# Scaling keys on VectorE ahead of a convolution, in two blocks of a transformer kernel

## The diff under test

In block one, the scaling of the third key tile moves from behind `conv(l, 4)`, `silu(l, 3)` and `keys_out(l, 1)` to ahead of them. In block two, the scaling of the first two key tiles moves from behind `conv(l, 9)` and `silu(l, 8)` to ahead of them. Nothing is added or left out.

```diff
                 silu(l, 2)
                 keys_out(l, 0)
                 queries(l, 2)
+                keys(l, 2)
                 conv(l, 4)
                 silu(l, 3)
                 keys_out(l, 1)
-                keys(l, 2)
                 queries(l, 3)
                 conv(l, 5)
                 silu(l, 4)
@@
                     tt(vb[:, t, :, :], by_heads(bank[:, :]), bc(sm[:, 11, t, :], P), ALU.mult).then_inc(*free)
+                scale_keys(l, 0)
+                scale_keys(l, 1)
                 conv(l, 9)
                 silu(l, 8)
-                scale_keys(l, 0)
-                scale_keys(l, 1)
                 scale_keys(l, 2)
                 scale_keys(l, 3)
                 decay_args(l, 0)
```

## What the kernel has to compute

```python
# block one, per layer: the recurrent mixer's inputs, and the attention's keys
qk = silu(causal_depthwise_conv(concat([mq, mk]), m_conv_w[l], m_conv_b[l]))
kv = (rms_norm(c_kv, kv_gain) @ w_ukv).reshape(B, S, A_HEADS, A_NOPE + A_V_DIM)
k = concat([k_nope, broadcast(k_rope)], axis=-1)
k = rms_norm(k, kh_gain)          # a factor for each token and head
# block two, per layer: keys of unit length for each token and head
def l2norm(x):
    return x * lax.rsqrt(jnp.sum(x * x, axis=-1, keepdims=True) + NORM_EPS)
```

## Baseline

| what | value |
|---|---|
| time, median of 3 (lowest to highest) | 2043.91 us (2043.87 to 2045.6) |
| profiled execution, time / span | 2042.86 us / 2041.0 us |
| TensorE busy | 1903.3 us (93%) |
| VectorE busy | 789.5 us (39%) |
| ScalarE busy | 460.6 us (23%) |
| GpSimd busy | 431.1 us (21%) |
| mean granted TensorE clock | 0.96 of full |
| share of TensorE in the chain that ended last | 87% |
| share of VectorE in that chain | 5% |
| VectorE idle ahead of `conv(l, 4)`, block one, first layer | 4.56 us |
| VectorE idle ahead of `conv(l, 9)`, block two, each layer | 4.23 us |

### Its profile

The page is one execution under the profiler, slowest core; times in us unless marked ns, Lnnn a source line. Parts: engine busy times, 40 slices in busy tenths (PEclk is TensorE's granted clock), DMA queues, the critical chain, the costliest instruction groups (busy, mean ns, idle before and its releaser), DMA issues.

```text
span 2041.0 us, 24822 instructions
## 1 busy us (share of the span) xinstructions
PE 1903.3 (93%) x9590; PEld 1130.8 (55%) x9590; DVE 789.5 (39%) x1981; ACT 460.6 (23%) x1245; POOL 431.1 (21%) x463
## 2 busy tenths in 40 slices
PE   7999897999996999998889999699999989999997
PEld 4566555555553556555544555354568645456773
DVE  2735336221213553535411121234557242355644
ACT  3333210111112333221111111121222112122221
POOL 0101311434332000320333433000141000013300
PEclk9999897999997999988899999899999999998999
DMA  5121065999963022037799995212021021200201
GB/s 221 36 86 42 0 278 202 416 410 373 370 257 148 34 78 83 1 128 280 276 423 373 388 397 211 115 42 83 31 73 42 34 93 42 83 31 32 83 1 42
DMA packets 52821, 323.33 MB, mean 158 GB/s; under 512 B 20876, under 2 KB 22188, under 8 KB 29920
## 3 DMA queue, kind: packets, MB, share of 16 engines
q1 hardware_dynamic: 33344, 292.28, 36.2%
q0 software_dynamic: 19360, 29.45, 4.0%
HBM read 404.21 MB, written 30.93 MB: 213 GB/s over the span
## 4 chain that ended last, share of the span: by engine, by line
PE 87%; DVE 5%; DMA 4%; ACT 1%; issue 1%; POOL 0%; SPq 0%; POOLq 0%; DVEq 0%; ACTq 0%
PE bank L934 15%; PE bank L564 14%; PE bank L2201 11%; PE bank L2187 9%; PE bank L952 8%; PE bank L576 4%; PE bank L2375 3%; PE bank L2366 3%; DMA b_nat<-xn_rows,b_rows_ix 2%; PE bank L550 2%; PE bank L916 2%; PE bank L2172 2%; PE bank L2164 1%; PE bank L922 1%; PE bank L651 1%
## 5 line engine op out<-in xcount | busy, mean ns | idle before, releaser
L934 PE MATMUL bank<-b_arena,b_nat 128*64 128x256 f32 x3008 | 344.9, 382 | 3.7 <-DVE b_nat L1414 3.7
L564 PE MATMUL bank<-b_arena 128*128 128x512 f32 (+2 forms) x768 | 307.6, 555 | 3.5 <-issue 2.2
L934 PEld LDWEIGHTS bank<-b_arena,b_nat 128*64 128x64 f32 x3008 | 218.6, 138 | 153.2 <-issue 59.9
L1414 DVE TENSOR_TENSOR b_nat<-bank,b_prm 128x512 f32<-128x512 f32 x94 | 65.1, 692 | 437.6 <-PE bank L916 437.5
L2201 PE MATMUL bank<-b_actT,b_ring 128*128 128x512 f32 x512 | 224.0, 594 | 0.0
L564 PEld LDWEIGHTS bank<-b_arena 128*128 128x128 f32 x768 | 144.8, 193 | 137.7 <-issue 107.8
L952 PE MATMUL bank<-b_arena,b_ebuf 128*64 128x512 f32 x752 | 184.6, 612 | 1.9 <-ACT b_ebuf L1255 1.9
L2187 PE MATMUL bank<-b_ring,b_actT 128*128 128x384 f32 (+1 forms) x512 | 177.0, 504 | 8.2 <-DVE b_actT L3078 8.2
L1387 POOL DMA_INDIRECT y_rows<-b_va,b_rows_ix x94 | 95.5, 1016 | 313.3 <-ACT b_va L1263 305.5
L2201 PEld LDWEIGHTS bank<-b_actT,b_ring 128*128 128x128 f32 x512 | 96.0, 190 | 114.9 <-issue 113.8
L2187 PEld LDWEIGHTS bank<-b_ring,b_actT 128*128 128x128 f32 x512 | 98.8, 196 | 79.1 <-issue 33.4
(11 more groups left out here) (368 smaller groups left out, 2457.9 us busy)
## 6 DMA issues: line engine op xcount, KB each, us to landing
b_arena<-in_w SPq DMA_DIRECT2D x64, 2048.0 KB, 11.2
b_arena<-in_w SPq DMA_DIRECT2D x64, 1024.0 KB, 9.1
b_ring<-in_w_t SPq DMA_DIRECT2D x8, 2048.0 KB, 8.4
b_arena<-in_w SPq DMA_DIRECT2D x8, 1536.0 KB, 8.9
b_ring<-in_w_n2b SPq DMA_DIRECT2D x6, 1536.0 KB, 6.9
b_arena<-in_w_out SPq DMA_DIRECT2D x4, 2048.0 KB, 7.4
b_arena<-y_rows SPq DMA_DIRECT2D x8, 1024.0 KB, 7.9
b_ring<-in_w_out SPq DMA_DIRECT2D x4, 2048.0 KB, 7.8
```

The source lines that it names most:

```text
L564: ins = pe.matmul(bank[:, 0:width], actT[:, k, tok(i)], w[:, k, :], start=k == 0, stop=k == KD - 1)
L934: ins = pe.matmul(psum[2 + b % 2][f * CAP:(f + 1) * CAP, 0:256], xgT[:, b % 2, k % 4, k // 4, :], w[:, k, f, :], start=k == 0, stop=k == K ...
L1414: return dve.tensor_tensor(out, a, b, op)
```

## Expected

The prediction took TensorE to bound the kernel in both stretches, idle there only for VectorE's key scaling. Idle time of 14.9 us plus 7.6 us of slow clock gave 22.5 us, less 1.5 us for new waits: 2023 us, from 2018 to 2030.

## On the chip

Run time went down by 1.0%.

| | before | after |
|---|---|---|
| time, median of 5 (lowest to highest) | 2043.91 us (2043.48 to 2045.96) | 2024.33 us (2020.11 to 2024.95) |
| span of the profiled execution | 2041.0 us | 2022.8 us |
| mean granted TensorE clock | 0.96 | 0.961 |

The ratio is 0.9897, 95% interval 0.9886 to 0.9908: the change is faster by 19.6 us of the medians, by 21 us of the ratio (0.0103 × 2043.9).

A forecast was written before the change was run, and what follows sets the result against it.

The forecast's parts named there:

- The scaling can run early and does not hold up the convolution: Both blocks, VectorE: factors ready at 87.7 and 1463.9 us, then over 2 us idle before the chunk's first tap.
- the feared way to a slower kernel: Early scaling delays convolution, banks free later, chain 1 to 2 us later a layer: 2049 us; slower by over 0.2%: 0.02.
- All of the idle time goes: TensorE's waits on key scaling, 3.0 us per layer in block one, 4.5 us in block two, vanish: 14.9 us.
- A second term: Half-clock stretches after the waits go: about 1.6 us per block-one layer, 1.6 and 2.8 us in block two, 7.6 us.
- 1.5 us taken off for small new waits: Chain from squares of keys 2 and 3 to masked matrices moves up about 5 us against TensorE's 6 to 7.

## Looking back

### Why the prediction was right, and where a term was off

The main cause of the measured outcome is this. In four places, one in each layer of each block, TensorE stood waiting for VectorE to scale keys (3.0 us in each layer of block one, for a bank that the scaling frees, and 4.46 us in each layer of block two, for the scaled keys themselves), and VectorE did the scaling only after a convolution that itself waited for TensorE's chunk. With the scaling ahead of the convolution all four waits, 14.9 us, are gone from the trace, and with them 6.7 us that TensorE's work around and behind them had taken longer, mostly at 1.2 GHz. About 3.5 us of this were lost again further on, so that the span fell by 18.2 us. The kernel went from 2043.91 to 2024.33 us, ratio 0.9897 (0.9886 to 0.9908).

*The scaling can run early and does not hold up the convolution.* Right. VectorE starts both convolutions when ScalarE's first tap arrives, with 1.09 us and 3.03 us of idle time ahead of them, where it had 4.56 and 4.23 us. So the feared way to a slower kernel, that the early scaling waits for its factors and holds up the convolution, did not come about: in block one VectorE did wait 2.38 us for the factors, until 87.55 us, and still was done before the tap. No new wait for a convolution's bank appeared, and with the scaling of block one moved alone the kernel took 0.9962 (0.9949 to 0.9975) of before, with that of block two alone 0.9927 (0.9902 to 0.9951): 7.8 and 14.9 us, together what both give as far as these intervals can tell.

*All of the idle time goes.* Right: 14.9 us of waits before, none on these lines after.

*A second term: after each wait the clock sits at 0.50, and without the waits that stretch goes, 7.6 us.* The mechanism was right for three of the four places; for the fourth the trace was read wrongly. With the order of before kept and the waits filled with unneeded products of nearly their length, so that TensorE had little idle time left, the granted clock stayed at 1.00 there and the kernel took 0.9961 (0.9948 to 0.9973) of before: 8.0 us (5.5 to 10.6) from TensorE's activity alone, of which 5.4 us are found in the trace at these places. With the whole change the measured terms are 2.0, 0.3, 1.7 and 2.8 us, 6.7 us in all. The mis-sized one is the second layer of block one, which the prediction put at 1.6 us like the first: the trace of before has no slow stretch there, its sixteen matmul records behind the wait took 7.03 us against 7.94 us in the first layer, and the granted clock was 1.00. With block two's part alone moved, the same place did run slowly. A 3.0 us wait was followed by the lower clock in three of the four cases traced, a 4.46 us wait in all four. The clock after a 3.0 us wait is thus partly chance, and a term read from one trace is one draw of it.

The Trainium skill, "TensorE: Matmul & The Clock Gate", section "What's actually happening", says that idle time takes the array's clock from the higher level to the lower one, and that the monitor which decides this runs free of the kernel's start, so that the moment of the change varies. By that rule one 3.0 us wait may lower the clock and the next not, and the traces agree, with the second layer at full and at half clock in two kernels that are the same up to there.

*1.5 us taken off for small new waits, since the chain from ScalarE's squares of keys over the decays to the masked matrices moves up by only 5 us.* About right. TensorE now waits 0.27 and 0.29 us for the second masked matrix, and its lead over the kernel before shrinks by 0.5 us in each layer there, 1.0 us in all. The chain's slack was just used up, as read.

*Not foreseen:* 1.57 us lost at the query sums in the first layer of block two, where a stretch at half clock lasted longer than before. The stretch from the query sums (one-column products that add up the squares of the queries) to the inverse levels takes 44.1 to 44.2 or 45.8 us in a layer: 44.2 and 45.8 us in the kernel before, 45.8 and 44.2 us with only block one's key scaling moved, 44.1 and 44.1 us with only block two's. Both traces of the whole change have 45.8 us in both layers. No run shows that the order of work brings this about, and none rules it out. Another 0.9 us were lost in small pieces elsewhere.

*The sum.* The prediction's 14.9 + 7.6 - 1.5 = 21.0 us stands against 19.6 us of the medians, 21 us of the ratio and 18.2 us of the two traced spans. That it came so near is in part luck: the second term was 0.9 us too large, the new waits cost 0.5 us less, 2.5 us of losses were not foreseen, and single executions of the kernel after lie up to 4.8 us apart (2020.11 to 2024.95 us).

### What to carry to other kernels

When an engine's program puts short ready work behind work that waits for the bounding engine, look whether the bounding engine waits for the short work in turn: the price is then the whole chain between, here 0.6 to 0.7 us of scaling behind 3 us of taps and SiLU product, and in block one 1 us of copies as well. Count the clock with the wait: idle stretches of TensorE of 3.0 and 4.46 us cost here up to 2.8 us more behind them, those of 3.0 us in three of four cases only, so give that term a range and not a value. And where an early chain gains less than TensorE, read its slack: it sets the next wait.

### What the runs showed of the hardware that was not expected

TensorE's clock also fell where it was not shown idle. The query sums, in block two, are products with a single column (32 matmul records), and during them or within 1 us of their end the granted clock sank to 0.50 with the engine shown busy all the time. It did so in both layers of all seven traces, with the change and without it. Windows of the kernel before (query sums from 1504.42 to 1508.10 us) and of the kernel after (from 1491.32 to 1495.50 us), first layer of block two:

```profile
1508.00:1510.00 2.00, 2.00 (x15) 2.00 (x16) 0.86 (x2) 0.00 (x0) 0.82 (x1) 0.76 0.04 8
1510.00:1512.00 2.00, 2.00 (x7) 1.39 (x7) 0.69 (x1) 0.00 (x0) 1.60 (x2) 0.50 0.00 0
1512.00:1514.00 2.00, 2.00 (x7) 1.13 (x6) 0.00 (x0) 0.00 (x0) 0.12 (x1) 0.89 0.00 0
```

```profile
1493.00:1495.00 2.00, 2.00 (x17) 2.00 (x16) 0.00 (x0) 0.00 (x0) 0.00 (x0) 0.80 0.00 0
1495.00:1497.00 2.00, 2.00 (x11) 2.00 (x10) 0.17 (x1) 0.00 (x0) 0.00 (x0) 0.50 0.03 8
1497.00:1499.00 2.00, 2.00 (x11) 2.00 (x11) 0.69 (x1) 0.00 (x0) 1.27 (x1) 0.50 0.00 0
1499.00:1501.00 2.00, 2.00 (x5) 1.09 (x5) 0.69 (x1) 0.00 (x0) 1.27 (x1) 0.50 0.00 0
```

The dip is longer after than before (three windows at 0.50 against one), which goes with the 1.57 us lost there. That the narrow products bring it about was not tested, and a busy TensorE in these views can hide short gaps between them; that its length changes from layer to layer and kernel to kernel is read from the stretches of 44.1 to 45.8 us above.
